# Two-layer decoder trunk: the first expert contraction as one 512-column matmul per upper weight block, its two halves added on VectorE

## The chip, the core and the metric

The kernel runs on one core of a Trainium2 chip. The metric is device time in microseconds of one execution, as the median of several runs: 2294.34 us before (2292.79 to 2294.65 in 3 runs). TensorE multiplies matrices into PSUM, VectorE and ScalarE work on PSUM and SBUF, GpSimd works on SBUF, and SyncE starts the transfers.

## What is computed

The reference is a hybrid decoder with 256 tokens and model width 1024: a Mamba2 SSD mixer in layer 0, an HGRN2 mixer in layer 1, each followed by a PEER feed-forward block, and a last RMSNorm. The change lies in the PEER block:

```python
def one_block(xb):
    q = (xb @ w_query).reshape(nb, PEER_N_HEADS, 2, PEER_D_HALF)
    sc = jnp.einsum('nhcd,hckd->nhck', q, sub_keys)
    top_s, top_i = lax.top_k(sc, PEER_TOPK)
    cand_s = top_s[:, :, 0, :, None] + top_s[:, :, 1, None, :]
    best_s, best_pos = lax.top_k(cand_s.reshape(nb, PEER_N_HEADS, -1), PEER_TOPK)
    idx = ...                     # which 16 of the 128 x 128 experts, per token and head
    gate = jax.nn.softmax(best_s, axis=-1)
    act = gelu(einsum('nhkd,nd->nhk', expert_u[idx], xb))
    return einsum('nhk,nhkd->nd', gate * act, expert_v[idx])
```

The kernel does not gather: it multiplies the tokens with all 16384 rows of `expert_u` (the first expert contraction, stages `u0` and `u1`), takes the gelu of everything, multiplies with a matrix of gates that is zero where an expert was not chosen, and multiplies with all of `expert_v` (stages `v0`, `v1`).

## The kernel before, in words

Weights arrive in the order of the table `STREAM` (L55) as tiles of 128 x 1024 fp32, 512 KB each; a `u` stage has 128 tiles. Four buffers `raw` take the transfers, which SyncE starts one by one as buffers come free (`load`, L338). Every fp32 number is used as the sum of two parts that TensorE takes in its faster fp32r form: ScalarE copies the tile to the upper part `whi` (`hi`, L433), and GpSimd subtracts to get the lower part `wlo` (`lo`, L388, the instruction at L392). The activations were split the same way into `hhi` and `hlo`. TensorE then makes, for each of the 8 blocks of 128 rows of a tile, three products (`split`, L687, the matmul at L697): `whi` with `hhi`, `whi` with `hlo`, `wlo` with `hhi`, each of 256 columns (the tokens), all added up in one PSUM bank. That is 24 matmuls of 256 columns per tile. `project` (L710) runs over the tiles, four per loop round, in PSUM banks 0 to 3, and waits for `evac` before it writes a bank again. ScalarE takes the gelu straight from the bank (`gelu`, L631) to column block t of `big`; that copy empties the bank.

There is no scheduler: each engine has its own instruction list, in the order of the code, and semaphores between them (`hi_done`, `lo_pool`, `mm_done`, `evac`).

While TensorE works through a `u` stage, VectorE chooses the experts (L1374 to L1437): for each of two blocks of 128 tokens and each of 8 heads a **head**, that is the two top-16 searches over 128 scores (`top16`, L1358), the 256 sums of candidates (L1384) and a third top-16 over those; after the eight heads the **index stretch** of the block (L1392 to L1416: type changes, then twice a comparison over 2048 elements at L1403, a product at L1407 and a sum at L1410, then a copy and a subtraction); after both blocks the **bit stretch** (L1420 to L1427), which spells the indices in bits. Column blocks 72 and up of `big` hold the working space of this choice, so from tile 72 (`SCRATCH0`) on ScalarE waits until it is done. At tile 96 (`LISTS_AT` times 4) TensorE transposes the gates in between.

## Time and profile before

| | |
|---|---|
| runs | 2294.34 us median (2292.79 to 2294.65) |
| profiled execution | 2293.73 us, of which the trace spans 2291.9 us |
| TensorE matmul | 2150.5 us busy, 94% of the span |
| GpSimd | 1323.5 us, 58% |
| VectorE | 1159.5 us, 51% |
| ScalarE | 1063.1 us, 46% |
| memory | 345.64 MB moved, 151 GB/s mean |

A busy time is the time in which an engine has at least one instruction under way. Matmuls overlap one another, so the duration of one (about 285 ns for 256 columns) says less than the distance between the starts of two. Of the span, each `u` stage takes about 380 us and each `v` stage about 348 us.

### The profile page before, as it was taken

The numbers are of one execution on the slowest core, as the hardware profiler recorded it, in microseconds if no ns is written. First come the engines' busy times: TensorE is split into PE (matmuls) and PEld (weight loads), VectorE is DVE, ScalarE is ACT, GpSimd is POOL, SyncE is SP. The second block draws the span as 40 slices with busy tenths as digits, with TensorE's granted clock in tenths as the row PEclk, the third lists the DMA queues.
The fourth block names the chain that finished last, engine by engine and source line by source line (L and its number), as shares of the span: only waits on it lengthen the run. The fifth ranks groups of instructions, "written<-read, shape, count | busy, mean of one in ns | idle before, by whom it ended". The sixth has DMA issues, their size and how long they took to land.

```text
span 2291.9 us, 42131 instructions
## 1 busy us (share of the span) xinstructions
PE 2150.5 (94%) x14535; PEld 1978.5 (86%) x14562; DVE 1159.5 (51%) x1857; ACT 1063.1 (46%) x1535; POOL 1323.5 (58%) x648
## 2 busy tenths in 40 slices
PE   6878889999999999999988978999999999999998
PEld 6876889999999888888878968999999988888886
DVE  3988517992000974444434661599400088444444
ACT  3444345444544445555544434544454444555553
POOL 4660657998886035555548515798888802555552
PEclk9988999999999999999999979999999999999999
DMA  4440444555664046666544304455566503666663
GB/s 146 155 146 1 147 129 156 166 169 181 198 197 142 1 140 193 194 194 192 195 128 147 129 20 146 156 167 164 189 194 189 187 1 104 194 192 194 193 194 102
DMA packets 97707, 345.64 MB, mean 151 GB/s; under 512 B 10480, under 2 KB 14064, under 8 KB 97264
## 3 DMA queue, kind: packets, MB, share of 16 engines
q1 hardware_dynamic: 94512, 340.67, 46.8%
q10 hardware_dynamic: 3136, 4.19, 0.7%
q8 instruction: 35, 0.57, 0.1%
q14 instruction: 24, 0.20, 0.0%
HBM read 341.68 MB, written 3.15 MB: 150 GB/s over the span
## 4 chain that ended last, share of the span: by engine, by line
PE 55%; issue 23%; POOL 20%; DVE 1%; ACT 0%; POOLq 0%; another core or an unknown queue 0%; ACTq 0%; DVEq 0%
PE bank L998 30%; POOL wlo L392 20%; PE bank L697 17%; PE bank L977 5%; PE bank L965 2%; PE bank L737 0%; DVE big L1032 0%; POOLq L396 0%; POOLq L391 0%; ACT whi L438 0%; DVE rstd L1030 0%; DVE big L1470 0%; ACT hhi L656 0%; POOL hlo L426 0%; POOL big L410 0%
## 5 line engine op out<-in xcount | busy, mean ns | idle before, releaser
L392 POOL TENSOR_TENSOR wlo<-raw,whi 128x1024 fp32r<-128x1024 f32 x384 | 966.6, 2524 | 428.1 <-ACT whi L438 427.2
L697 PE MATMUL bank<-hhi,whi 128*128 128x256 f32 x3072 | 880.8, 287 | 76.2 <-DVE hlo L1042 33.7
L697 PE MATMUL bank<-hlo,whi 128*128 128x256 f32 x3072 | 875.9, 285 | 0.0
L697 PE MATMUL bank<-hhi,wlo 128*128 128x256 f32 x3072 | 875.5, 285 | 0.0
L438 ACT ACTIVATE whi<-raw 128x1024 fp32r<-128x1024 f32 x640 | 675.5, 1056 | 382.7 <-PE bank L998 333.5
L697 PEld LDWEIGHTS bank<-hhi,whi 128*128 128x128 f32 x3072 | 596.8, 194 | 84.1 <-issue 66.0
L426 POOL TENSOR_TENSOR hlo<-big,hhi 128x256 fp32r<-128x256 f32 x256 | 352.9, 1380 | 515.5 <-ACT hhi L661 515.5
L697 PEld LDWEIGHTS bank<-hlo,whi 128*128 128x128 f32 x3072 | 596.7, 194 | 0.1
L697 PEld LDWEIGHTS bank<-hhi,wlo 128*128 128x128 f32 x3072 | 596.4, 194 | 0.0
L1466 DVE TENSOR_TENSOR wlo<-raw,whi 128x1024 fp32r<-128x1024 f32 x256 | 316.8, 1239 | 367.0 <-ACT whi L438 366.9
L998 PE MATMUL bank<-whi,hhi 128*128 128x512 f32 x1024 | 315.5, 389 | 3.5 <-POOL hlo L426 3.5
L998 PE MATMUL bank<-wlo,hhi 128*128 128x512 f32 x1024 | 315.3, 389 | 0.0
L998 PE MATMUL bank<-whi,hlo 128*128 128x512 f32 x1024 | 315.1, 389 | 0.0
L633 ACT ACTIVATE big<-bank 128x256 f32 x256 | 98.4, 385 | 397.6 <-PE bank L697 397.5
L998 PEld LDWEIGHTS bank<-whi,hhi 128*128 128x128 f32 x1024 | 192.0, 188 | 44.1 <-DVE wlo L1466 4.4
L998 PEld LDWEIGHTS bank<-wlo,hhi 128*128 128x128 f32 x1024 | 192.2, 188 | 40.0
L998 PEld LDWEIGHTS bank<-whi,hlo 128*128 128x128 f32 x1024 | 192.2, 188 | 39.9
L1452 DVE SCALAR_TENSOR_TENSOR raw<-bank,gate_t 128x512 f32<-128x512 f32 x128 | 88.4, 692 | 192.8 <-PE bank L965 188.3
L977 PEld LDWEIGHTS bank<-raw,hhi 128*128 128x128 f32 x1024 | 134.1, 191 | 20.1 <-ACT hhi L656 2.0
L977 PE MATMUL bank<-raw,hhi 128*128 128x128 f32 x1024 | 135.1, 275 | 1.1 <-ACT hhi L656 1.1
L461 ACT ACTIVATE big<-bank 128x256 f32 (+1 forms) x104 | 39.9, 384 | 175.8 <-PE bank L697 175.8
L656 ACT ACTIVATE hhi<-bank 128x512 fp32r<-128x512 f32 x128 | 76.2, 597 | 92.4 <-PE bank L965 91.4
(218 smaller groups left out, 1433.6 us busy)
## 6 DMA issues: line engine op xcount, KB each, us to landing
raw<-w_u SPq DMA_DIRECT2D x256, 512.0 KB, 3.4
raw<-w_v SPq DMA_DIRECT2D x256, 512.0 KB, 4.3
raw<-w_ssd_in SPq DMA_DIRECT2D x40, 512.0 KB, 3.5
raw<-w_q SPq DMA_DIRECT2D x32, 512.0 KB, 3.5
raw<-w_hgrn_in SPq DMA_DIRECT2D x32, 512.0 KB, 3.5
raw<-w_ssd_out SPq DMA_DIRECT2D x16, 512.0 KB, 3.5
raw<-w_hgrn_out SPq DMA_DIRECT2D x8, 512.0 KB, 3.6
big<-keys SPq DMA_DIRECT2D x2, 1024.0 KB, 6.3
```

Source lines behind the costliest of these rows:

```text
L392: nc.gpsimd.tensor_tensor(wlo[:, r, :, :], raw[:, r, :, :], whi[:, r, :, :].bitcast(F32), ALU.subtract).then_inc(lo_pool, 1)
L426: nc.gpsimd.tensor_tensor(hlo[:, r, :], big[:, bass.ds(j, 1), :].rearrange("p a b -> p (a b)"), hhi[:, r, :].bitcast(F32), ALU.subtract).t ...
L438: nc.scalar.activation(whi[:, r, :, :], raw[:, r, :, :], ACT.Copy).then_inc(hi_done, 1)
L461: nc.scalar.activation(dst(t), bank[r][:, 0:T], ACT.Copy).then_inc(evac, 1)
L633: nc.scalar.activation(col(t), bank[r][:, 0:T], ACT.Gelu).then_inc(evac, 1)
L656: nc.scalar.activation(oha[n % 4], bank[4 + n % 2][:, :].rearrange("p (n k) -> p n k", n=4), ACT.Relu).then_inc(oha_done, 1)
L697: ins = nc.tensor.matmul(out, w[:, r, k, :], h[:, k, :], start=start and n == 0, stop=stop and n == 3 * KC - 1, **kw)
L965: nc.tensor.matmul(bank[4 + 2 * c + n % 2][:, :], feat_rows[:, 2 * c + n // 32, n % 32 // 4, :], signs[:, 4 * (n % 4):4 * (n % 4) + 4, :], ...
L977: ins = nc.tensor.matmul(bank[n % 4][:, P * t:P * (t + 1)], oha[n % 4][:, t, :].bitcast(F32), ohb[n % 4][:, t, :], start=True, stop=True)
L998: ins = nc.tensor.matmul(bank[4 + 2 * b + e][:, :], c[:, r, tok], w[:, r, 4 * e:4 * e + 4, :], start=False, stop=True, skip_group_check=True)
L1452: nc.vector.scalar_tensor_tensor(out=ohb[n % 4], in0=bank[6 + n % 2][:, :].rearrange("p (n k) -> p n k", n=4), scalar=0.0, in1=gate_t[:, 4 ...
L1466: nc.vector.tensor_tensor(wlo[:, r, :, :], raw[:, r, :, :], whi[:, r, :, :].bitcast(F32), ALU.subtract).then_inc(lo_dve, 1)
```

## The change

The upper and lower activations come to lie side by side in one tensor `acts` of shape [128, 8, 2, 256], so that one matmul of 512 columns multiplies a block of `whi` with both. The `whi`-`hhi` product and the `whi`-`hlo` product then stand in the two halves of a PSUM bank; the `wlo`-`hhi` products are added to the first half. VectorE adds the halves into `big` (`expert_sum`), which frees the bank (semaphore `usum`), and ScalarE takes the gelu in place in SBUF, three tiles behind. Only the `u` stages are changed. The sums stand at fixed places in VectorE's list: three in every head, two in each index stretch, four in the bit stretch, and in loops after that. TensorE waits for a tile's `wlo` only after the eight wide matmuls.

```diff
-        hhi = sb("hhi", [P, KC, T], F32R)
-        hlo = sb("hlo", [P, KC, T], F32R)
+        acts = sb("acts", [P, KC, 2, T], F32R)
+        hhi, hlo = acts[:, :, 0, :], acts[:, :, 1, :]
...
-                def gelu(t, r, g):
-                    act.wait_ge(mm_done, g + 1)
-                    nc.scalar.activation(col(t), bank[r][:, 0:T], ACT.Gelu).then_inc(evac, 1)
-                stream(f"u{layer}", gelu, 0, SCRATCH0 // RAW)
+                def gelu(t):
+                    act.wait_ge(usum, 128 * layer + t + 1)
+                    nc.scalar.activation(col(t), col(t), ACT.Gelu).then_inc(evac, 1)
+                def experts(a, b):
+                    def body(i):
+                        for r in range(RAW):
+                            hi(FIRST[f"u{layer}"] + RAW * i + r + 2, (r + 2) % RAW)
+                            if not (isinstance(i, int) and i == 0 and r < 3):
+                                gelu(RAW * i + r - 3)
...
+            def experts(layer, a, b):
+                def body(i):
+                    for r in range(RAW):
+                        g = FIRST[f"u{layer}"] + RAW * i + r
+                        pe.wait_ge(hi_done, g + 1)
+                        if isinstance(i, int) and i == 0:
+                            pe.wait_ge(evac, EVAC[f"u{layer}"] + r - BANKS + 1)
+                        else:
+                            pe.wait_ge(usum, 128 * layer + RAW * i + r - BANKS + 1)
+                        for k in range(KC):
+                            nc.tensor.matmul(bank[r][:, :], whi[:, r, k, :], acts[:, k, :, :], start=k == 0,
+                                             stop=k == KC - 1)
+                        pe.wait_ge(lo_pool, POOL_LO[f"u{layer}"] + RAW * i + r + 1)
+                        for k in range(KC):
+                            ins = nc.tensor.matmul(bank[r][:, 0:T], wlo[:, r, k, :], hhi[:, k, :], start=False,
+                                                   stop=True, skip_group_check=True)
+                        ins.then_inc(mm_done, 1)
...
-                project(f"u{layer}", 0, LISTS_AT)
+                experts(layer, 0, LISTS_AT)
...
+                def expert_sum(t, r):
+                    dve.wait_ge(mm_done, FIRST[f"u{layer}"] + t + 1)
+                    out = ...
+                    nc.vector.tensor_reduce(out, bank[r][:, :].rearrange("p (e t) -> p t e", e=2), AX.X,
+                                            ALU.add).then_inc(usum, 1)
...
                     for h in range(PH):
+                        sums()
                         top16(...)
+                        sums()
                         settle()
                         own_step(nc.vector.tensor_tensor(...))
                         settle()
+                        sums()
                         top16(...)
...
                         own_step(nc.vector.tensor_reduce(lst[:, c, b * P:(b + 1) * P], e3, AX.X, ALU.add))
+                        sums()
                         settle()
...
-                ins.then_inc(feat_v, 1)
+                    if f == BITS - 1:
+                        ins.then_inc(feat_v, 1)
+                    if f % 2:
+                        sums()
+                sums()
+                sum_rounds(SCRATCH0 // RAW)
+                sums(RAW)
                 dve.wait_ge(gexp, layer + 1)
```

TensorE, stage `u0`, one tile before (bank 0 of the loop; these six rows are the first of 24 of one pattern):

```order
L697 MATMUL bank0<-hhi,whi 128x256 [waits evac]
L697 MATMUL bank0<-hlo,whi 128x256
L697 MATMUL bank0<-hhi,wlo 128x256
L697 MATMUL bank0<-hhi,whi 128x256
L697 MATMUL bank0<-hlo,whi 128x256
L697 MATMUL bank0<-hhi,wlo 128x256
```

and the same tile and the next one now:

```order
L753 REGISTER_ALU [waits hi_done]
L755 MATMUL bank0<-acts,whi 128x512 [waits usum]
L755 MATMUL bank0<-acts,whi 128x512 x7
L759 MATMUL bank0<-acts,wlo 128x256 [waits lo_pool]
L759 MATMUL bank0<-acts,wlo 128x256 x7
L749 REGISTER_ALU
L753 REGISTER_ALU [waits hi_done]
L755 MATMUL bank1<-acts,whi 128x512 [waits usum]
```

A tile has 16 matmuls in place of 24, and the bank now waits for VectorE (`usum`) where it waited for ScalarE (`evac`).

VectorE, end of the eighth head of a token block and beginning of its index stretch, before (`big`, `small` and `iota` are SBUF tensors):

```order
L1384 TENSOR_TENSOR big<-big 128x256
L1362 MAX small<-big 128x8
L1365 MAX_INDEX big<-small,big 128x8
L1366 MATCH_REPLACE big<-small,big 128x256
L1369 MAX small<-big 128x8
L1372 MAX_INDEX big<-small,big 128x8
L1392 CAST big<-big 128x256
L1393 TENSOR_SCALAR big<-big 128x128
L1394 TENSOR_SCALAR big<-big 128x128
L1396 CAST big<-big 128x256
L1403 TENSOR_TENSOR big<-big,iota 128x2048
L1407 TENSOR_TENSOR big<-big 128x2048
```

and the same place now:

```order
L1419 TENSOR_REDUCE big<-bank 128x256
L1447 TENSOR_TENSOR big<-big 128x256
L1419 TENSOR_REDUCE big<-bank 128x256
L1402 MAX small<-big 128x8
L1405 MAX_INDEX big<-small,big 128x8
L1406 MATCH_REPLACE big<-small,big 128x256
L1409 MAX small<-big 128x8
L1412 MAX_INDEX big<-small,big 128x8
L1456 CAST big<-big 128x256
L1457 TENSOR_SCALAR big<-big 128x128
L1458 TENSOR_SCALAR big<-big 128x128
L1460 CAST big<-big 128x256
```

Two of the new sums (L1419, they read a PSUM bank) stand around the candidate sums of every head, and none in the nine rows behind them. The rest of the index stretch follows at once:

```order
L1467 TENSOR_TENSOR big<-big,iota 128x2048
L1471 TENSOR_TENSOR big<-big 128x2048
L1474 TENSOR_REDUCE small<-big 128x128
L1419 TENSOR_REDUCE big<-bank 128x256
L1467 TENSOR_TENSOR big<-big,iota 128x2048
L1471 TENSOR_TENSOR big<-big 128x2048
L1474 TENSOR_REDUCE small<-big 128x128
L1419 TENSOR_REDUCE big<-bank 128x256
L1478 COPY small<-small 128x8
L1480 TENSOR_TENSOR small<-small 128x128
```

One sum stands behind each group of three long instructions, so the index stretch has two, 12 rows and three rows behind the sum ahead of them.

## Rows read from the trace of the kernel before

**Rows 1.** Windows, layer 0: first eight heads, index stretch, u0 after the bit stretch
```profile
356.30:403.50 47.20, 47.20 (x396) 47.02 (x395) 44.97 (x200) 24.43 (x37) 36.23 (x15) 1.00 0.49 153
403.50:431.60 28.10, 24.73 (x201) 23.94 (x200) 27.71 (x13) 11.51 (x17) 26.93 (x9) 1.00 0.46 148
528.10:740.00 211.90, 209.55 (x1744) 209.08 (x1744) 1.53 (x4) 101.28 (x150) 170.59 (x71) 1.00 0.58 183
```
**Rows 2.** Line L697 in u0 and u1: ns min/median/max, first to last start us
```profile
L697 PE MATMUL bank<-hhi,whi x1024: 277/283/381, 359.0 to 738.3; 128*128 128x256 f32 x171
L697 PE MATMUL bank<-hhi,whi x1024: 278/283/381, 1458.8 to 1837.7; 128*128 128x256 f32 x171
```
**Rows 3.** Chain that ended last: start us, us, engine and line, matmuls (u0, v0)
```profile
646.67 92.16 PE bank L697 x768
827.76 348.46 PE bank L998 x1536
```
**Rows 4.** Lines L1410, L1431, L1443, L1452 of VectorE: ns min/median/max
```profile
L1410 DVE TENSOR_REDUCE small<-big x8: 2286/2286/2289, 413.3 to 1600.4; 128x128 f32<-128x2048 f32 x8
L1431 DVE TENSOR_REDUCE small<-small x2: 420/420/420, 577.8 to 1677.3; 128x16 f32<-128x256 f32 x2
L1443 DVE TENSOR_TENSOR big<-big,bank x128: 677/677/687, 743.2 to 1924.6; 128x512 f32<-128x512 f32 x128
L1452 DVE SCALAR_TENSOR_TENSOR raw<-bank,gate_t x128: 680/692/694, 740.1 to 1922.6; 128x512 f32<-128x512 f32 x128
```
**Rows 5.** Timeline of VectorE, the start of one head and of the next
```profile
369.68 0.47 DVE L1362 MAX8 big<-big 128x8 f32<-128x128 f32 x2
...
375.25 0.47 DVE L1362 MAX8 big<-big 128x8 f32<-128x128 f32 x2
```
**Rows 6.** Timeline of VectorE, first index stretch and the next head's start
```profile
403.54 0.34 DVE L1392 CAST big<-big 128x256 f32<-128x256 uint32 x1
...
404.52 4.37 DVE L1403 TENSOR_TENSOR big<-big,iota 128x2048 f32<-128x2048 f32 x1
408.93 4.38 DVE L1407 TENSOR_TENSOR big<-big 128x2048 f32<-128x2048 f32 x1
...
431.66 0.49 DVE L1362 MAX8 big<-big 128x8 f32<-128x128 f32 x2
```
**Rows 7.** Timeline of GpSimd around that stretch; in brackets its idle time before
```profile
401.33 2.41 POOL L392 TENSOR_TENSOR wlo<-raw,whi 128x1024 fp32r<-128x1024 f32 x1 [0.47 <-ACT whi L438]
...
407.24 24.17 POOL L392 TENSOR_TENSOR wlo<-raw,whi 128x1024 fp32r<-128x1024 f32 x7 [0.50 <-ACT whi L438]
```
**Rows 8.** Lines L1403, L1184 (GpSimd idle), L1384 of VectorE: ns min/median/max
```profile
L1403 DVE TENSOR_TENSOR big<-big,iota x8: 4374/4384/4392, 404.5 to 1591.6; 128x2048 f32<-128x2048 f32 x8
L1184 DVE TENSOR_TENSOR big<-big x8: 1217/1221/1225, 202.0 to 213.4; 128x1024 f32<-128x1024 f32 x8
L1384 DVE TENSOR_TENSOR big<-big x32: 424/468/2678, 359.2 to 1576.6; 128x256 f32<-128x256 f32 x32
```
**Rows 9.** The page's costliest groups: ScalarE's conversions (busy, mean ns, idle before)
```profile
L438 ACT ACTIVATE whi<-raw 128x1024 fp32r<-128x1024 f32 x640 | 675.5, 1056 | 382.7 <-PE bank L998 333.5
```
**Rows 10.** Timeline of VectorE, bit stretch: its start, one long instruction, the last
```profile
504.96 0.42 DVE L1420 CAST big<-small 128x512 uint32<-128x512 f32 x1
...
513.90 2.51 DVE L1426 TENSOR_SCALAR big<-big 128x512 bf16<-128x512 uint32 x1
...
525.58 2.51 DVE L1426 TENSOR_SCALAR big<-big 128x512 bf16<-128x512 uint32 x1
```
**Rows 11.** Timeline of TensorE at the end of u0: last matmul, next one, its wait
```profile
738.54 0.28 PE L697 MATMUL bank<-hhi,wlo 128*128 128x256 f32 x1
739.62 0.81 PE L965 MATMUL bank<-signs,small 128*128 128x512 bf16 x3 [0.80 <-ACT big L633]
```
**Rows 12.** Windows: a pause of TensorE, then its first 2 us of dense work
```profile
227.50:235.50 8.00, 0.08 (x1) 0.01 (x1) 7.93 (x15) 2.14 (x3) 0.00 (x0) 0.80 0.00 0
237.00:239.00 2.00, 2.00 (x10) 1.91 (x10) 0.71 (x1) 1.43 (x2) 1.45 (x1) 0.50 0.03 8
```

In the groups of windows the columns are: from:to, length in us, busy us and instructions of TensorE's matmuls, of its weight loads, of VectorE, of ScalarE, of GpSimd, then the granted TensorE clock (1.00 is 2.4 GHz), the share of the transfer engines and GB/s.

More of the change, by code:

```diff
@@ L221, in trunk @@
         vt_mm = sem("vt_mm")
+        usum = sem("usum")
         sc_mm = sem("sc_mm")
@@ L299, in trunk @@
         halff = work(tkw + 1920, 256, 2)
-        oha = [hhi[:, 2 * r:2 * r + 2, :].rearrange("p a (b k) -> p (a b) k", k=P) for r in range(4)]
+        oha = [acts[:, r, :, :].rearrange("p a (b k) -> p (a b) k", k=P) for r in range(4)]
         ohb = [raw[:, 2 + r // 2, 4 * (r % 2):4 * (r % 2) + 4, :] for r in range(4)]
@@ L629, in _ @@
                 nc.scalar.preload_act_table(ACT.Gelu)
-                def gelu(t, r, g):
-                    act.wait_ge(mm_done, g + 1)
-                    nc.scalar.activation(col(t), bank[r][:, 0:T], ACT.Gelu).then_inc(evac, 1)
-                stream(f"u{layer}", gelu, 0, SCRATCH0 // RAW)
+                def gelu(t):
[7 more added lines that the diff above has]
+                                gelu(RAW * i + r - 3)
+                    if a == 0:
+                        body(0)
+                        a = 1
+                    with act.Fori(a, b) as i:
+                        body(i)
+                experts(0, SCRATCH0 // RAW)
                 act.wait_ge(lists, 2 * layer + 2)
@@ L640, in _ @@
                 act.dma_start(feat_out_t[layer].rearrange("c t f k -> t c f k"), feat).then_inc(feat_out, 16)
-                stream(f"u{layer}", gelu, SCRATCH0 // RAW, 26)
+                experts(SCRATCH0 // RAW, 26)
                 act.wait_ge(lt_v, layer + 1)
@@ L646, in _ @@
                     .then_inc(feat_in, 16)
-                stream(f"u{layer}", gelu, 26)
+                experts(26, 32)
+                for t in range(125, 128):
+                    gelu(t)
                 for n in range(64):
@@ L726, in project @@
                         body(i)
+            def experts(layer, a, b):
[15 more added lines that the diff above has]
+                        ins.then_inc(mm_done, 1)
+                if a == 0:
+                    body(0)
+                    a = 1
+                with pe.Fori(a, b) as i:
+                    body(i)
             def clear():
@@ L954, in _ @@
                 ins.then_inc(lt_mm, 1)
-                project(f"u{layer}", LISTS_AT)
+                experts(layer, LISTS_AT, 32)
                 pe.wait_ge(evac, EVAC[f"u{layer}"] + 128)
@@ L1372, in top16, with sums, sum_rounds @@
                         own_step(nc.vector.max_index(indices[i][:, 8:16], values[i][:, 8:16], spare[i]))
+                def expert_sum(t, r):
+                    dve.wait_ge(mm_done, FIRST[f"u{layer}"] + t + 1)
+                    out = big[:, t, :] if isinstance(t, int) else \
+                        big[:, bass.ds(t, 1), :].rearrange("p a b -> p (a b)")
+                    nc.vector.tensor_reduce(out, bank[r][:, :].rearrange("p (e t) -> p t e", e=2), AX.X,
+                                            ALU.add).then_inc(usum, 1)
+                summed = [0]
+                def sums(n=1):
+                    for _ in range(n):
+                        expert_sum(summed[0], summed[0] % RAW)
+                        summed[0] += 1
+                def sum_rounds(b):
+                    assert summed[0] % RAW == 0
+                    with dve.Fori(summed[0] // RAW, b) as i:
+                        for r in range(RAW):
+                            expert_sum(RAW * i + r, r)
+                    summed[0] = RAW * b
                 for b in range(NB):
@@ L1434, in _ @@
                                         ALU.mult).then_inc(gate_v, 1)
+                sum_rounds(LISTS_AT)
                 dve.wait_ge(lt_mm, layer + 1)
                 nc.vector.tensor_copy(gate_t[:, :], bank[4][:, 0:T]).then_inc(lt_v, 1)
+                dve.wait_ge(feat_out, 16 * layer + 16)
+                sum_rounds(32)
                 dve.wait_ge(lt_v, layer + 1)
```

## The prediction

> **What bounds the kernel now.** I read the busy shares first (TensorE's matmuls cover 94% of the span), then windows over one `u` stage, since only these stages change. During the heads TensorE has no gap, in the index stretch it is busy 24.73 of 28.10 us, and after the bit stretch 209.55 of 211.90 us [rows 1]. So TensorE bounds the stage, with small holes while VectorE works on indices. A `u` stage runs from 359.0 to 738.8 us in layer 0 and from 1458.8 to 1838.2 in layer 1 (the last `whi` product starts half a microsecond before the end [rows 2]), 379.6 us on average. The chain of waits gives TensorE's pace without gaps: 92.16 us for 768 matmuls of 256 columns, so 120.0 ns each, and 348.46 us for 1536 of 512 columns, so 226.9 ns [rows 3]. At 24 x 120.0 = 2.880 us a tile, 128 tiles are 368.6 us; 11.0 us of a stage are waits.
>
> VectorE is the engine to look at next. It is all but full for 171 us of each stage, with work that nobody waits for closely: heads, index stretches, bits. The change puts TensorE's banks behind that work.
>
> **TensorE's tile.** Twice the columns cost 106.9 ns more, so 13 ns of each matmul do not depend on columns. The columns of a tile stay 6144; 8 matmuls and 8 weight loads fewer save 8 x 13 = 105 ns: 8 x 226.9 + 8 x 120.0 = 2.775 us. I take it in full: the wide matmuls have the shape and type of those of `v0`. 128 tiles are 355.2 us, 13.4 less. The 11.0 us of old waits fall as well, as `wlo` is needed 8 x 226.9 = 1.8 us later in a tile and any wait that is left is counted anew below. What weighs against it is the rule of the Trainium skill, "TensorE: Matmul & The Clock Gate", Back-to-back issue gap, that a lone matmul costs its columns plus 2.5 ns: by it the tile would save 20 ns. The step from 120.0 to 226.9 ns contradicts that for this stream, whose every matmul has a weight load.
>
> **The sum's price.** A reduction on VectorE took 2286 ns for 2048 inputs and 420 ns for 256, one input per cycle and a fixed part; that gives 0.69 us for 512. Two-operand instructions that read 512 elements from PSUM, one of them with strides, took 677 and 692 ns [rows 4]. Since successive instructions overlap a little, I count 0.66 us a sum.
>
> **Heads.** A head takes 369.68 to 375.25, so 5.57 us [rows 5], with three sums 7.55. TensorE needs 3 x 2.775 = 8.33 us for the three tiles. That would leave 0.8 us, but one instruction has to share. Two-input instructions of VectorE and those of GpSimd keep each other out: the long ones at L1403 and L1407 take 4.37 us next to GpSimd [rows 6], all eight at L1403 within 18 ns, while 1024 elements took 1.22 us with GpSimd idle [rows 8], so 2048 would be 2.29. The rest, 2.1 us, is waiting for GpSimd's instruction of 2.41 us to end; GpSimd in turn stretches from 2.41 to 24.17 / 7 = 3.45 us [rows 7]. The reduction, with one input, never waited (2286 to 2289). In the heads the candidate sums (L1384) mostly got away with 0.47 us, once with 2.68 [rows 8]; they slide in right behind a GpSimd instruction. GpSimd will be busy 2.41 of 2.775 us, so they end up waiting for its next end, and the 0.8 us are used up: heads run at TensorE's pace, and VectorE makes up no lag in them.
>
> **Index stretch.** This is where the price falls. Time 0 is the end of the last head's third sum. In that rhythm TensorE is then 1.85 us into a tile: a conversion takes 1.06 us [rows 9], so GpSimd starts 1.2 us behind a tile's end and ends 3.6 behind it, 0.8 into the next tile; then candidates 0.35 and sum 0.66. It may finish this tile and three more, until 9.3, and then has no bank. VectorE: search 2.3, type changes 1.0 (403.54 to 404.52 [rows 6]) behind a GpSimd instruction of which 2.2 are left, one more GpSimd instruction 2.4, three long instructions 3 x 2.29, sum 0.66: 15.5. There are no more GpSimd instructions in the way, as ScalarE's conversions now queue behind a gelu that waits for the missing sum. TensorE waits 6.2 us. Its one tile ends at 18.3; the second sum comes 6.9 + 2.4 + 0.66 = 9.9 us behind the first, at 25.4: another 7.1. Copy and subtraction (0.5 us without waits) and the next head follow. First stretch: 13.3 us. The second starts with less lead, and between one and two GpSimd instructions in the way: 8.4 to 11.8, I take 10, + 7.1 = 17.
>
> **Bit stretch.** 504.96 to 528.1, of which I take 16 us for port waits: an instruction on 512 elements takes 2.51 us where the type change ahead of it took 0.42 [rows 10], and about eight did. With four sums, and a GpSimd instruction in the way of every second pair, it takes 14 us against 11.1 for four tiles; with the copy ahead, 4.5 us of waits.
>
> **Sum.** 13.3 + 17 + 4.5 = 35 us of waits per stage. At the end TensorE waited 0.80 us for the last gelu [rows 11]; now a sum stands between, 0.75 us more. New stage: 355.2 + 35 + 0.75 = 391.0, against 379.6: 11.4 us longer, 22.8 for both. The profiled execution took 2293.73 us, so 2316.5; the runs' median lies 0.6 above it: **2317 us**. At nothing I cost: gelu (ScalarE is busy half the time, and reads SBUF three tiles late), the transfers (3.4 us landing, as before), the strided `hhi`, and the later sums: from tile 56 VectorE has 2.775 us for each 0.66. No change is at 23.7 us of waits.
>
> **Bounds.** If no port wait came about, the first stretch would be 1.5 + 4.8 = 6.3 and all three about 15 us. If all of before stayed (28.1 us a stretch and 23.1 for bits, plus sums), the chain to the 56th sum would be 1.4 + 133.2 + 2 x 29.4 + 25.7 = 219 us where 58 tiles take 161: 58 us. Long pauses also let TensorE's clock fall: behind a pause of 8 us it ran at 0.50, 1.2 GHz, in its first 2 us of dense work [rows 12]. Where a bank is missing anyway that hides; at most 2.5 us per stage stay in the range.
>
> **Rivals.** *Faster:* ports are mostly free. A waiting TensorE leaves GpSimd nothing to do, and the candidate sums show that VectorE can slip into gaps. With 15 us of waits a stage takes 371.0, so 8.6 less, and the time is 2277. It decides where the waits are below 23.7, that is, if the type changes and the first long pair meet no GpSimd instruction at all. Against it: all eight long instructions at L1403 waited [rows 8]. 0.13. *Much slower:* every port wait of before stays: 355.2 + 58 + 0.75 = 414, 2 x 34.4 more, 2363. For it speaks that all eight of those waited; against it, that GpSimd runs out of tiles. 0.12. *TensorE saves only the lone matmul's fixed part:* tile 2.86, 366.1 + 34.6 + 0.75 = 401.5, 2338 us; the rows of `v0` speak against it. 0.03. [...] That the matmuls are not merged is excluded by the order of instructions.
>
> **Numbers.** My forecast keeps 0.72, with 24 to 46 us of waits. Within 0.2% of before (4.6 us, about what a measurement of this kernel can tell) lie waits of 21 to 26 us, the low edge of the forecast: 0.09. Faster: 0.14, the first rival and little else. Slower: 0.77. The range takes waits from 17 to 49 us, 6.6 less and 25.4 more per stage: 2281 to 2345; outside lie half of the first rival and most of the second.
>
> **What would show it.** Right: from the bit stretch on, 2.775 us between tiles; sums of about 0.69 us; in each index stretch two pauses of TensorE of 5 to 12 and about 7 us that end with a sum; no pause in the heads. Wrong: sums above 1 us (then the heads are VectorE's, and all is slower); long instructions at 2.29 us throughout and index stretches under 19 us (the faster rival); pauses in the heads; or tiles at 2.86.

## The result and the profile after

| | median of the runs | lowest to highest | runs |
|---|---|---|---|
| before | 2293.57 us | 2291.28 to 2294.65 | 4 |
| with the change | 2322.38 us | 2321.91 to 2325.48 | 4 |

The ratio is 1.0129, with a 95% interval of 1.0115 to 1.0143: the change makes the kernel 29 us slower. The forecast was 2317 us, in a range of 2281 to 2345.

The span of the profiled execution grew from 2291.9 to 2320.7 us. The waits of TensorE over the whole program come first (who waits for whom; us in total, times, longest):

```profile
PE bank L755 <- DVE big L1419: 46.5, 10, 6.4
...
PE bank L1005 <- ACT big L634: 2.7, 2, 1.4
```

L755 is the merged product of the upper weights and L1419 the new sum. Ten pauses, five in each `u` stage, are nearly all of the idle time that the change has brought. Where in the stage they lie is told by the same windows as in [rows 1], and by two more around the first index stretch (the columns are those given there):

```profile
356.30:403.50 47.20, 47.20 (x280) 41.84 (x280) 39.01 (x137) 25.68 (x36) 40.39 (x17) 1.00 0.51 170
403.50:431.60 28.10, 28.10 (x163) 24.71 (x162) 27.27 (x89) 13.73 (x21) 24.20 (x11) 1.00 0.56 186
429.90:452.80 22.90, 12.58 (x60) 10.62 (x59) 22.54 (x16) 3.12 (x6) 7.53 (x3) 0.80 0.28 92
452.80:458.00 5.20, 5.20 (x19) 4.34 (x19) 5.10 (x19) 3.00 (x6) 4.13 (x2) 0.57 0.12 21
560.00:750.00 190.00, 190.00 (x1091) 167.21 (x1090) 50.38 (x72) 95.10 (x140) 158.88 (x67) 1.00 0.58 193
```

In the heads TensorE has no gap (47.20 of 47.20 us, and again up to 431.6), and behind the bit stretch it has none either (190.00 of 190.00; before, 209.55 of 211.90). In the index stretch it is busy for 12.58 of 22.90 us, while VectorE is busy for 22.54. The clock column fell as well: 0.80 in the stretch and 0.57 in the 5 us behind it, which are partly at the lower level, 1.2 GHz.

The lines of the new and the moved instructions (ns min/median/max, first to last start in us). The first two rows answer to [rows 2]: L755 is given for each `u` stage.

```profile
L755 PE MATMUL bank<-acts,whi x1024: 389/393/796, 358.6 to 749.2; 128*128 128x512 f32 x171
L755 PE MATMUL bank<-acts,whi x1024: 387/393/797, 1474.0 to 1864.9; 128*128 128x512 f32 x171
```

```profile
L1419 DVE TENSOR_REDUCE big<-bank x256: 668/691/693, 361.8 to 1866.4; 128x512 f32 x68, 128x256 f32<-128x512 f32 x60
L1447 DVE TENSOR_TENSOR big<-big x32: 414/1570/2569, 365.7 to 1631.5; 128x256 f32<-128x256 f32 x32
L1467 DVE TENSOR_TENSOR big<-big,iota x8: 2280/2286/2293, 435.3 to 1646.6; 128x2048 f32<-128x2048 f32 x8
L1471 DVE TENSOR_TENSOR big<-big x8: 2291/3318/4349, 437.6 to 1649.0; 128x2048 f32<-128x2048 f32 x8
```

A stage now runs from 358.6 to about 750.5 and from 1474.0 to about 1866.2 (the last upper product starts 1.3 us ahead of the end of the lower ones): 391.9 and 392.2 us, against 379.6 on average before. The sum takes 0.69 us. L1005 is the matmul behind the last gelu of a stage (1.35 us in each). L1447 is the addition of the candidates in the heads, L1467 and L1471 are the long pair of the index stretch (in [rows 8] L1447 is L1384 and L1467 is L1403): the candidates went from a median of 468 ns to 1570, and L1467 fell from 4384 to 2286.

The chain itself is read from two timelines of the first index stretch: VectorE first (start us, us, engine and line, what it does).

```profile
427.01 0.69 DVE L1419 TENSOR_REDUCE big<-bank 128x256 f32<-128x512 f32 x1
...
429.98 2.45 DVE L1456 CAST big<-big 128x256 f32<-128x256 uint32 x1
...
432.74 2.48 DVE L1460 CAST big<-big 128x256 f32<-128x256 uint32 x1
435.26 2.29 DVE L1467 TENSOR_TENSOR big<-big,iota 128x2048 f32<-128x2048 f32 x1
437.58 2.29 DVE L1471 TENSOR_TENSOR big<-big 128x2048 f32<-128x2048 f32 x1
439.91 2.29 DVE L1474 TENSOR_REDUCE small<-big 128x128 f32<-128x2048 f32 x1
442.11 0.68 DVE L1419 TENSOR_REDUCE big<-bank 128x256 f32<-128x512 f32 x1
...
445.02 4.35 DVE L1471 TENSOR_TENSOR big<-big 128x2048 f32<-128x2048 f32 x1
...
451.61 0.68 DVE L1419 TENSOR_REDUCE big<-bank 128x256 f32<-128x512 f32 x1
```

Now TensorE in the same stretch, with its idle time in brackets, and then the end of `u0` ([rows 11] before):

```profile
431.33 2.00 PE L755 MATMUL bank<-acts,whi 128*128 128x512 f32 x8
...
434.13 2.00 PE L755 MATMUL bank<-acts,whi 128*128 128x512 f32 x8
...
442.85 3.78 PE L755 MATMUL bank<-acts,whi 128*128 128x512 f32 x8 [5.77 <-DVE big L1419]
...
452.35 3.78 PE L755 MATMUL bank<-acts,whi 128*128 128x512 f32 x8 [4.55 <-DVE big L1419]
```

```profile
751.85 1.04 PE L1005 MATMUL bank<-signs,small 128*128 128x512 bf16 x4 [1.35 <-ACT big L634]
```

From the start of the sum at 427.01 to that of the next at 442.11 it takes VectorE 15.1 us, and the third comes 9.5 us later. Without a pause TensorE needs 2.79 us for a tile (2.80 between the rounded starts 431.33 and 434.13), so it runs out of its four banks and restarts at 442.85 and at 452.35, each time 0.06 us behind the end of a sum. The eight wide matmuls behind a pause take 3.78 us instead of 2.00, at the lower clock. Whether that costs time is the question of one of the experiments.

### The profile page after: what moved, and what is told of

The parts are those of the page before. It is cut to its first block, busy times and chain, and to the rows that moved or that the text cites. A ratio compares the mean times of both kernels' runs of the same rounds, so it can differ in the third digit from the quotient of the medians.

```text
span 2320.7 us, 38563 instructions
## 1 busy us (share of the span) xinstructions
PE 2149.5 (93%) x12514; PEld 1887.3 (81%) x12514; DVE 1302.3 (56%) x2113; ACT 1069.2 (46%) x1535; POOL 1291.9 (56%) x648
## 4 chain that ended last, share of the span: by engine, by line
PE 74%; DVE 21%; issue 2%; POOL 1%; ACT 1%; DMA 0%; SPq 0%; DVEq 0%; POOLq 0%; ACTq 0%
PE bank L1038 30%; PE bank L755 13%; PE bank L713 12%; PE bank L759 7%; PE bank L1017 5%; PE bank L1005 2%; DVE big L1419 2%; DVE big L1447 2%; DVE big L1181 2%; POOL wlo L393 1%; DVE big L1412 1%; DVE big L1405 1%; DVE big L1471 1%; DVE big L1406 1%; PE bank L833 1%
## 5 line engine op out<-in xcount | busy, mean ns | idle before, releaser
L427 POOL TENSOR_TENSOR acts<-big,acts 128x256 fp32r<-128x256 f32 x256 | 352.5, 1378 | 523.1 <-ACT acts L677 523.0
L755 PE MATMUL bank<-acts,whi 128*128 128x512 f32 x2048 | 528.1, 401 | 46.6 <-DVE big L1419 46.5
L1038 PE MATMUL bank<-whi,acts 128*128 128x512 f32 x2048 | 547.8, 389 | 3.4 <-POOL acts L427 3.4
L755 PEld LDWEIGHTS bank<-acts,whi 128*128 128x128 f32 x2048 | 377.0, 193 | 117.7 <-DVE big L1419 44.6
L1038 PEld LDWEIGHTS bank<-whi,acts 128*128 128x128 f32 x2048 | 384.2, 188 | 84.0 <-DVE wlo L1540 4.4
L713 PE MATMUL bank<-acts,whi 128*128 128x256 f32 x2048 | 386.1, 291 | 60.0 <-DVE acts L1082 33.7
L1419 DVE TENSOR_REDUCE big<-bank 128x512 f32 (+1 forms) x256 | 175.2, 686 | 406.4 <-PE bank L759 405.4
L713 PEld LDWEIGHTS bank<-acts,whi 128*128 128x128 f32 x2048 | 332.3, 199 | 64.2 <-issue 63.1
L1038 PE MATMUL bank<-wlo,acts 128*128 128x512 f32 x1024 | 315.3, 389 | 0.0
L759 PEld LDWEIGHTS bank<-acts,wlo 128*128 128x128 f32 x2048 | 285.3, 194 | 20.9
L713 PE MATMUL bank<-acts,wlo 128*128 128x256 f32 x1024 | 296.4, 289 | 0.0
L759 PE MATMUL bank<-acts,wlo 128*128 128x256 f32 x2048 | 290.5, 286 | 0.0
L1038 PEld LDWEIGHTS bank<-wlo,acts 128*128 128x128 f32 x1024 | 192.2, 188 | 40.0
L713 PEld LDWEIGHTS bank<-acts,wlo 128*128 128x128 f32 x1024 | 204.0, 199 | 0.0
```

Of the source, the lines that this page charges most:

```text
L427: nc.gpsimd.tensor_tensor(hlo[:, r, :], big[:, bass.ds(j, 1), :].rearrange("p a b -> p (a b)"), hhi[:, r, :].bitcast(F32), ALU.subtract).t ...
L713: ins = nc.tensor.matmul(out, w[:, r, k, :], h[:, k, :], start=start and n == 0, stop=stop and n == 3 * KC - 1, **kw)
L755: nc.tensor.matmul(bank[r][:, :], whi[:, r, k, :], acts[:, k, :, :], start=k == 0, stop=k == KC - 1)
L759: ins = nc.tensor.matmul(bank[r][:, 0:T], wlo[:, r, k, :], hhi[:, k, :], start=False, stop=True, skip_group_check=True)
L1038: ins = nc.tensor.matmul(bank[4 + 2 * b + e][:, :], c[:, r, tok], w[:, r, 4 * e:4 * e + 4, :], start=False, stop=True, skip_group_check=True)
L1419: nc.vector.tensor_reduce(out, bank[r][:, :].rearrange("p (e t) -> p t e", e=2), AX.X, ALU.add).then_inc(usum, 1)
```

## The experiments

**Theory.** The merge makes TensorE faster; the sum takes this back and more. What the sum costs is not its 0.69 us but where it stands: banks come free in the order of VectorE's instructions, so any stretch in which VectorE does something else for longer than the banks last becomes idle time of TensorE. **Rivals:** the slow clock behind the pauses is the price; or the merge gains nothing; or the sums crowd VectorE by their sheer number.

Each run was compared with runs of the kernel before on the same chip. Medians in us, and the ratio to the kernel before with its interval:

| kernel | median | ratio |
|---|---|---|
| merge without sum | 2264.95 | 0.9881 (0.9864 to 0.9897) |
| sum without merge | 2341.93 | 1.0216 (1.0199 to 1.0233) |
| the change, six more sums in and behind each index stretch | 2282.66 | 0.9954 (0.9937 to 0.9970) |
| the change, TensorE kept busy in four of its five pauses | 2321.16 | 1.0122 (1.0105 to 1.0138) |
| the change, eight banks | 2306.76 | 1.0057 (1.0040 to 1.0073) |
| eight banks and more sums | 2269.92 | 0.9898 (0.9881 to 0.9914) |
| four banks, narrow tiles in the index stretches | 2275.89 | 0.9921 (0.9904 to 0.9938) |
| eight banks, more sums, a sum behind every bit | 2272.51 | 0.9915 (0.9901 to 0.9928) |
| the same, bits stored two rounds later | 2264.45 | 0.9874 (0.9859 to 0.9889) |
| narrow tiles, bits stored two rounds later | 2273.83 | 0.9917 (0.9904 to 0.9931) |

### The two halves of the change, each alone

The merge alone; the sums are gone, and gelu reads the lower half of the bank:

```diff
-                    act.wait_ge(usum, 128 * layer + t + 1)
-                    nc.scalar.activation(col(t), col(t), ACT.Gelu).then_inc(evac, 1)
+                    act.wait_ge(mm_done, g + 1)
+                    nc.scalar.activation(col(t), bank[r][:, 0:T], ACT.Gelu).then_inc(evac, 1)
...
                 def sums(n=1):
-                    for _ in range(n):
-                        expert_sum(summed[0], summed[0] % RAW)
-                        summed[0] += 1
+                    pass
```

> The wide matmuls alone. The whi-hlo half of the bank is left unread, so the lower activations are missing from the first contraction; ScalarE takes the gelu from the first half as it did before and frees the bank; VectorE has no sums. Theory (the merge is worth its full 8 x 13 ns a tile and ends the waits for wlo, and all of the loss comes from the sums in VectorE's list): a u stage takes 128 x 2.79 us + 1 to 3 us of waits, 358 to 361 us, against 379.6 before; the time is 2252 to 2260. Rival 1 (merging saves only the fixed part of a lone matmul): 366 us and the old waits, 2285 to 2293. Rival 2 (the wide matmuls themselves bring waits): no faster than before.

Measured: 2264.95 us, 27.1 less than the 2292.02 of the kernel before beside it, and 5 above the range that was expected. The direction is the theory's, the gain is smaller than it had. (This run leaves the product with the lower activations out of the result.) A `u` stage takes 364.2 us, 15.4 less than before. Of that 128 x (2.880 - 2.793) = 11.1 us are the shorter tile; the rest are fewer waits, to which the later wait for `wlo` belongs as well, and that was not tried by itself. TensorE still waited 4.8 us in `u0`, now for the lower weights, and two lines of this run tell why (L1443 and L1447 are the long pair here; ns min/median/max):

```profile
L1443 DVE TENSOR_TENSOR big<-big,iota x8: 2291/4406/4436, 407.8 to 1581.1; 128x2048 f32<-128x2048 f32 x8
L1447 DVE TENSOR_TENSOR big<-big x8: 4357/4372/4381, 410.1 to 1585.6; 128x2048 f32<-128x2048 f32 x8
```

Without the pauses for sums GpSimd is busy again (24.57 of the 25 us from 405.0 on), and 14 of the 16 instructions of the pair wait for it: all eight at L1447, and all at L1443 but the first one of each layer, behind a type change that took 2.45 us or more. Before the change all 16 waited [rows 6, 8]; in the profile after only four do, every second one at L1471. So the 2.29 us that L1467 takes there are no gain of the change: most of them are there because TensorE's pause leaves GpSimd nothing to do.

The sum alone; a tile has its 24 matmuls of 256 columns back, in the two halves of the bank:

```diff
-                            nc.tensor.matmul(bank[r][:, :], whi[:, r, k, :], acts[:, k, :, :], start=k == 0,
-                                             stop=k == KC - 1)
+                            for e in range(2):
+                                nc.tensor.matmul(bank[r][:, T * e:T * (e + 1)], whi[:, r, k, :], acts[:, k, e, :],
+                                                 start=k + e == 0, stop=True, skip_group_check=True)
```

> The sums alone: TensorE makes its two whi products as two matmuls of 256 columns again, into the two halves of the bank; all else as in the change, the sum on VectorE too. Theory: TensorE needs 2.88 us a tile, and VectorE's list decides in the choice of experts, so a stage takes 128 x 2.88 = 368.6 us + 32 to 35 us of waits = 401 to 404 us, 9 to 12 more than the change; the time is 2340 to 2347. Rival (the loss comes from the wide matmuls): near before or faster than the change, 2290 to 2320.

Measured: 2341.93 us, as the theory had it. So the sum costs about 50 us without the merge and 57 with it (2322.38 against 2264.95), and the merge brings 27 us without the sum and 20 with it. The rival that the merge gains nothing is out. Both halves were needed to see that a gain of 20 to 27 us was there and was paid for twice over.

### More sums where VectorE is long away

The number of sums in all stays the same; six of them are taken earlier, in and behind each index stretch:

```diff
                     own_step(nc.vector.tensor_copy(halff, half))
+                    sums()
                     settle()
...
                             iota[:, 0:TOPK].unsqueeze(1).to_broadcast([P, PH * TOPK, TOPK]), ALU.is_equal))
+                        sums()
                         settle()
...
                             e4, e4, topf[:, :, c, :].unsqueeze(2).to_broadcast([P, PH, TOPK, TOPK]), ALU.mult))
+                        sums()
                         settle()
...
                                             .to_broadcast([P, PH, TOPK]), ALU.subtract).then_inc(lists, 1)
+                    sums()
```

(The two in the middle stand in a loop that runs twice.)

> The change with six more sums in each index stretch: one behind the type changes, one behind each long comparison and product, one at the end. Nothing is taken from VectorE. Theory (the place of the sums starves TensorE, two sums in 25 us where four banks cover 11): the pauses of 4 to 6 us go, a stage takes 362 to 372 us, and the time is 2260 to 2282, below before. Rival (VectorE has too much work in all, wherever the sums stand): the pauses only move, 2310 to 2325.

Measured: 2282.66 us, 0.7 above what was expected, 39.7 less than the change and 0.46% below the kernel before. TensorE's waits for the sum in `u0` fell from 23.6 us to 8.9. The same number of sums of the same length, in another order, turns a loss into a small gain: it is their place that costs, not their number. The rival of the crowded VectorE is out.

### Is the slow clock the price?

TensorE gets matmuls of zeros while it waits (24 to 28 ahead of tiles 28, 29, 54 and 55 and 10 ahead of tile 56, in a bank that the stage does not use). That covers four of the five pauses of the change; the fifth lies ahead of tile 58 and stays empty:

```diff
+IDLE_WORK = {28: 24, 29: 28, 54: 26, 55: 28, 56: 10}
...
+                        if isinstance(i, int):
+                            for _ in range(IDLE_WORK.get(RAW * i + r, 0)):
+                                nc.tensor.matmul(bank[6][:, :], zero[:, 0:P], zero[:, :], start=True, stop=True,
+                                                 skip_group_check=True)
```

> The change with 24 to 28 idle matmuls (10 at the last) on zeros into an unused bank ahead of the five tiles that the change makes wait, so that TensorE's clock has no pause to fall in. Theory: behind the pauses tiles run at 1.2 GHz, and of that only the last one of each stretch, 2.3 us, is not covered by the next pause; the time falls by 5 to 14 us to 2308 to 2317. Rival 1 (the slow tiles are wholly hidden): 2320 to 2325. Rival 2 (the slow tiles are the loss, all 10 us a stage of them): 2300 to 2304.

Measured: 2321.16 us, the same as the change within the noise. The window of the first index stretch, the tile behind the second pause and the one that follows it, and the sums ahead of the two restarts (columns as above):

```profile
429.90:452.80 22.90, 22.21 (x115) 14.74 (x116) 22.59 (x17) 3.91 (x5) 8.59 (x4) 1.00 0.37 112
```

```profile
453.73 2.12 PE L760 MATMUL bank<-acts,whi 128*128 128x512 f32 x8 [0.36 <-DVE big L1432]
...
456.64 2.00 PE L760 MATMUL bank<-acts,whi 128*128 128x512 f32 x8
```

```profile
443.51 0.68 DVE L1432 TENSOR_REDUCE big<-bank 128x256 f32<-128x512 f32 x1
...
453.00 0.68 DVE L1432 TENSOR_REDUCE big<-bank 128x256 f32<-128x512 f32 x1
```

The granted clock is 1.00 where it was 0.80, and the wide matmuls take 2.12 us instead of 3.78. Yet the sums come 9.49 us apart, as without this (442.11 to 451.61, 9.50): the first tile that ends sooner waits longer for the next sum. VectorE sets the pace up to that sum, and the lower clock of this tile hides in it.

The second slow tile does not hide, since no pause follows it. The change, and then this run at the bits:

```profile
457.46 1.99 PE L755 MATMUL bank<-acts,whi 128*128 128x512 f32 x8
...
554.47 2.11 PE L755 MATMUL bank<-acts,whi 128*128 128x512 f32 x8 [2.44 <-DVE big L1419]
```

```profile
553.77 3.65 PE L760 MATMUL bank<-acts,whi 128*128 128x512 f32 x8 [2.53 <-DVE big L1432]
```

From the restart to the next tile it takes 5.11 us in the change (452.35 to 457.46) and 2.91 here (453.73 to 456.64). Measured from the first tile of the stage, TensorE stays 2.2 us ahead of the change up to tile 57 (2.6 in `u1`), as the theory of this run had it. In the second stretch nothing is won in this way, as the next tile waits for a sum of the bits in both. Ahead of tile 58 both have a pause of 2.4 to 2.5 us; behind it the wide matmuls run at 2.11 us in the change and at 3.65 here (granted clock 1.00 and 0.52), and 1.5 us of the lead are lost. What is left is 0.6 us in `u0` (391.3 us) and 0.9 in `u1` (391.3). So the time is that of the first rival, but its mechanism is not: a slow tile was removed in one place and came in another. As the main price the slow clock is out: 2.2 to 2.6 of some 34 us of waits in a stage hung on it in the first stretch. That it costs nothing is not shown; a run without any slow tile was not made.

### A longer lead

All eight banks take turns instead of four, so TensorE may be eight tiles ahead of the sums; gelu follows seven tiles behind:

```diff
-                    for r in range(RAW):
-                        g = FIRST[f"u{layer}"] + RAW * i + r
+                    for m in range(8):
+                        r = m % RAW
+                        g = FIRST[f"u{layer}"] + 8 * i + m
...
-                            pe.wait_ge(usum, 128 * layer + RAW * i + r - BANKS + 1)
+                            pe.wait_ge(usum, 128 * layer + 8 * i + m - 8 + 1)
...
-                            nc.tensor.matmul(bank[r][:, :], whi[:, r, k, :], acts[:, k, :, :], start=k == 0,
+                            nc.tensor.matmul(bank[m][:, :], whi[:, r, k, :], acts[:, k, :, :], start=k == 0,
```

> The change with eight PSUM banks in place of four in the u stages (gelu seven tiles late in place of three); the sums stand where the change has them. Theory (the loss is the time by which VectorE's list of the choice is longer than the tiles that TensorE may be ahead): four more tiles of lead are 4 x 2.79 = 11.2 us less waiting in a stage, 381 us in place of 392, and the time is 2297 to 2305. Rival 1 (the loss belongs to each pause by itself, and eight banks, 22 us, cover an index stretch): 2255 to 2275. Rival 2 (banks are not what TensorE waits for): 2318 to 2325.

Measured: 2306.76 us, 1.8 above the theory's range, 15.6 less than the change and 14 more than the kernel before beside it. The `u` stages became 6.2 and 6.8 us shorter, where 11 were expected of each; the other 3 us lie between `v0` and `u1` (see below). The first index stretch keeps one pause of two (5.08 us at 457.52), the second keeps both (6.43 and 4.51): the first stretch has spent the four more tiles of lead, and the heads give VectorE no time to earn them back. The waits in `u0` are 18.7 us instead of 23.6. With the denser sums as well:

> Eight banks and the six more sums in each index stretch. Theory: of the 14 us of waits and slow tiles that more sums alone left in a stage, 11 go: 360 to 364 us a stage, 2258 to 2268 in all. Rival (VectorE's work as a whole is the bound, and a lead only puts it off): 2275 to 2285, as with four banks.

Measured: 2269.92 us, 2 above what was expected, and faster than both kernels. One pause per stage is left, at the bits: VectorE first, with two sums 8.3 us apart, then TensorE.

```profile
554.66 0.68 DVE L1426 TENSOR_REDUCE big<-bank 128x256 f32<-128x512 f32 x1
...
563.00 0.68 DVE L1426 TENSOR_REDUCE big<-bank 128x256 f32<-128x512 f32 x1
```

```profile
563.74 3.78 PE L762 MATMUL bank<-acts,whi 128*128 128x512 f32 x8 [4.20 <-DVE big L1426]
```

### No sum where none can be had

In the rounds around the two index stretches and in the bit stretch (24 of 128 tiles) a tile keeps its 24 narrow matmuls and needs no sum; gelu reads the bank as before:

```diff
+NARROW = (6, 7, 14, 15, 16, 17)
...
+                            if wide(at):
+                                nc.tensor.matmul(bank[r][:, :], whi[:, r, k, :], acts[:, k, :, :], start=k == 0,
+                                                 stop=k == KC - 1)
+                            else:
+                                for e in range(2):
+                                    nc.tensor.matmul(bank[r][:, 0:T], whi[:, r, k, :], acts[:, k, e, :],
+                                                     start=k + e == 0, stop=True, skip_group_check=True)
```

> A mixed form with four banks: the wide matmul and the sum on VectorE in the heads and behind the choice (104 tiles), and 24 matmuls of 256 columns with the gelu straight from PSUM, so no sum, in the index and bit stretches (24 tiles); wlo is waited for late in both. Theory (sums are free in the heads and behind the choice, and cost only in those stretches): 24 x 2.88 + 104 x 2.79 + 5 to 8 us of waits for wlo = 364 to 367 us a stage, 2264 to 2272 in all. Rival (the sums in the heads push the choice out as well): pauses in the heads, or behind the choice at tile 72, 372 us and more, 2280 or above.

Measured: 2275.89 us, 4 above what was expected. In `u0` TensorE waits for no sum in the index stretches and for 1.3 us in all behind the first of them; a wait of 5.0 us is left behind the bits, at 572.80.

### What is left at the bits

The pause of the eight-bank kernel looked like one more gap between two sums. So a sum was put behind every bit, and one behind the copy ahead of them:

```diff
                 step(nc.vector.tensor_copy(whole, idx))
+                sums()
...
-                    if f % 2:
-                        sums()
-                sums()
+                    sums()
```

> Eight banks and the denser sums of the run before, with one more sum behind the copy of the indices and one behind every bit (7 instead of 3) in place of one behind every second bit. In the run with eight banks and denser sums TensorE waits for VectorE once in each u stage, 4.20 us at the bit stretch (563.74), the same again in u1. Theory (the time is lost where the gap between two sums in order is longer than the lead of the banks): both waits go, 8.4 us less than its 2269.9, so 2259 to 2264 us and a ratio to the kernel before of 0.986 to 0.988; TensorE's waits for sums in u0 fall to under 0.5 us. Rival (what is left is set by the weight stream, the conversions or their queues, so that the 4.2 us are found again as a wait for upper or lower weights right behind): 2267 to 2272 us, ratio 0.989 to 0.991, with waits for whi or wlo of some 4 us in the stage.

Measured: 2272.51 us, no gain (the intervals of the two ratios overlap), half a microsecond above the rival's numbers. TensorE's waits grew from 4.2 to 7.2 us, and the profile still puts them down to a sum. ScalarE's timeline shows another releaser, of the rival's kind, a conversion that is late:

```profile
560.75 1.28 ACT L653 ACT_TABLE_LOAD   x1
571.21 0.41 ACTq L655 DMA_DIRECT2D feat<-big  x1
571.90 1.06 ACT L439 ACTIVATE whi<-raw 128x1024 fp32r<-128x1024 f32 x1 [9.87 <-DVE big L1505]
```

```profile
573.09 3.77 PE L762 MATMUL bank<-acts,whi 128*128 128x512 f32 x8 [6.56 <-DVE big L1426]
```

ScalarE stands for 9.87 us until the last bit (L1505) is written, since the store of the bits (L655) lies ahead of its next conversion of upper weights. The matmul at 573.09 starts 0.13 us behind the end of that conversion (571.90 + 1.06), not behind the sum that its row names: of the sums, that tile (74, with eight banks) needs the one of tile 66, which ended at 564.81. More sums among the bits end the bits later (at 571.2 us; without them at 568.9), so ScalarE, and with it TensorE, waits longer. The next kernel moves the store two rounds down in ScalarE's order:

```diff
+                experts(SCRATCH0 // RAW, SCRATCH0 // RAW + 2)
                 act.wait_ge(feat_v, layer + 1)
                 act.dma_start(feat_out_t[layer].rearrange("c t f k -> t c f k"), feat).then_inc(feat_out, 16)
-                experts(SCRATCH0 // RAW, 26)
+                experts(SCRATCH0 // RAW + 2, 26)
```

> The run before it with a sum behind every bit, and the store of the bits (a wait of ScalarE for the last bit, then one transfer) issued two rounds, 8 tiles, later in ScalarE's order. In that run ScalarE stands at this wait from 562.0 to 571.9, its next conversion of upper weights starts at 571.90, and TensorE, which has waited 6.56 us, restarts at 573.09. Theory (the pause is ScalarE's wait, which lies ahead of the conversions, and not the sum that the profile names): both waits of 7.2 us per u stage shrink to under 1.5 us, some 12 us less than its 2272.5, so 2257 to 2263 us, ratio to the kernel before 0.985 to 0.988. Rival (the sums between the bits hold TensorE): no change, 2269 to 2275 us, with a pause of 4 to 7 us left in the bit stretch.

Measured: 2264.45 us, 8 less, 1.5 above the theory's range and far from the rival's. This is the fastest of the kernels that leave nothing out, 1.26% below the kernel before, and as fast as the merge without any sum (2264.95). The later store is no part of the merge and was not tried on the kernel before; there TensorE waits for the upper weights once in `u0`, for 1.5 us. What is left of the waits (3.2 and 4.5 us in the two stages, where under 1.5 was expected) comes from VectorE:

```profile
563.68 2.50 DVE L1504 TENSOR_SCALAR big<-big 128x512 uint32<-128x512 uint32 x1
566.22 2.47 DVE L1506 TENSOR_SCALAR big<-big 128x512 bf16<-128x512 uint32 x1
568.61 0.68 DVE L1427 TENSOR_REDUCE big<-bank 128x256 f32<-128x512 f32 x1
569.21 0.41 DVE L1504 TENSOR_SCALAR big<-big 128x512 uint32<-128x512 uint32 x1
569.65 0.43 DVE L1506 TENSOR_SCALAR big<-big 128x512 bf16<-128x512 uint32 x1
```

ScalarE converts on, GpSimd gets its tiles, and a bit takes 4.97 us beside GpSimd (2.50 + 2.47) where it takes 0.84 without (0.41 + 0.43). In the mixed form the store was moved in the same way:

> The mixed form (narrow tiles, without sums, in the index stretches; four banks), with the store of the bits issued two rounds later in ScalarE's order. In the mixed form as it ran TensorE waited 5.0 and 4.9 us at the bit stretch (572.80), where ScalarE had stood for 7.1 us ahead of a conversion until the last bit. Theory: both go, some 9 to 10 us less than its 2275.9, so 2264 to 2268 us, ratio to the kernel before 0.988 to 0.990; what is left of TensorE's waits in a stage is about 1.5 us. Rival (the change of form itself stalls there, a narrow tile behind a wide one): no change, 2273 to 2278 us.

Measured: 2273.83 us, some 2 less (the intervals overlap), where 9 to 10 were expected. The pause at 572.80 is gone, so it was ScalarE's wait and not the change of form; but now the bits run at 5.1 us each beside GpSimd, the first sums behind them come late, and a pause of 3.8 us stands at 580.21. The number is the rival's, its mechanism is not.

## Why the prediction was right, and where its terms were off

The forecast was 391.0 us for a stage, of which 0.75 lie behind its last product; the 391.9 and 392.2 measured end at that product, so they stand against 390.2. The mechanism was forecast as it came: TensorE runs out of banks in the index stretches and at the bits, and restarts behind sums. The sum of the waits is nearer than its parts, which is luck in part. Term by term:

- **Tile: 2.775 us forecast, 2.793 measured** (22 tiles from 460.25 to 521.70, without a pause). The saving of 13 ns of each matmul that goes with its weight load is there: 87 ns a tile against 105 forecast. Over 128 tiles the difference is 2.3 us per stage. By the rule of the Trainium skill, "TensorE: Matmul & The Clock Gate", Back-to-back issue gap, which the page gives for an isolated matmul, the tile would have saved 20 ns and taken an estimated 2.86 us; in this stream, where each matmul has its own weight load, the measurement decides against it.
- **Sum: 0.69 us forecast, 0.691 median measured.**
- **Heads: TensorE's pace and no pause.** Right: 47.20 of 47.20 us busy. The candidate addition waits about 1.1 us for GpSimd (median 1570 ns against 468 [rows 8]); 0.8 was forecast.
- **First index stretch: 15.5 and 9.9 us between the sums, 15.1 and 9.5 measured.** The order of events was also as forecast: the port waits moved from the long pair (L1467 at 2286 ns) to the two type changes ahead of it (2.45 and 2.48 us), as GpSimd runs out of tiles. The one GpSimd instruction of 2.4 us that the second interval was given is the wait of the second L1471 (4.35 us): the first late sum releases a gelu, and with it a conversion and GpSimd.
- **Waits: 35 us per stage forecast, 34.4 measured**, which is 391.9 less 128 x 2.793 = 357.5. As idle time it is less, 23.6 us; most of the rest is tiles at the lower clock. By place it was 13.3 forecast and 15.0 measured in the first index stretch, 17 and 13.4 in the second, 4.5 and 5.3 at the bits, taking the time between the starts of tiles less 2.793. The errors cancel. Tiles 53 to 57 of `u0`:

```profile
521.70 2.00 PE L755 MATMUL bank<-acts,whi 128*128 128x512 f32 x8
531.08 3.78 PE L755 MATMUL bank<-acts,whi 128*128 128x512 f32 x8 [6.43 <-DVE big L1419]
540.67 3.75 PE L755 MATMUL bank<-acts,whi 128*128 128x512 f32 x8 [4.42 <-DVE big L1419]
546.19 2.10 PE L755 MATMUL bank<-acts,whi 128*128 128x512 f32 x8
549.08 2.00 PE L755 MATMUL bank<-acts,whi 128*128 128x512 f32 x8
```

- **Second stretch, 3.6 us too much.** It was to start with less lead and to meet more of GpSimd. Its first pause cost 6.6 us (521.70 to 531.08), against 5.9 in the first stretch and 10 forecast.
- **The lower clock, put at nothing in the sum.** In the first stretch 2.3 us of the 15.0 are the tile behind the second pause (5.11 us from 452.35 to 457.46), which no wait covers. The 2.5 us kept in the range for the clock were about right for this place. The other slow tiles end at a sum that comes no sooner for them, as forecast.
- **End of the stage: 0.75 us more forecast.** The wait grew by 1.35 - 0.80 = 0.55 us, and the way from the last product to the first matmul of `v0` by 0.8 (88.9 to 89.7).

The forecast was 5.4 us low in all; against the profiled execution (2322.5 us) it was 6.0. The two stages up to their last products grew by 24.9 us where 21.3 were forecast, which is 3.6 of it. Most of the rest lies from the last product of `v0` to the first of `u1`: 282.6 us before and 285.4 after. No change touches that part, and TensorE waits there as long as before (it is idle for 42.4 us in both), but its granted clock is 0.93 before and 0.91 after: the same matmuls at the lower level for longer. In the other kernels the part takes from 282.4 (eight banks, clock 0.93) to 286.5 us (eight banks and more sums, 0.90). Why the clock differs there stays open, and differences of 2 to 4 us between these kernels can come from it.

The faster rival (port waits gone) came partly true in its mechanism and not in its result: the first long pair did run free, but behind two type changes of 2.5 us. The rival with every port wait left is what the runs without pauses show (4406 ns in the middle at the first of the pair, 4372 at the second), only there GpSimd is busy because TensorE is.

## What to carry to other kernels

When a result needs one more step before its buffer is free, price the step by the longest stretch in which its engine does something else, not by its own duration: here sums of 0.69 us cost 34 us of waits per stage, and the same sums spread out, with a deeper ring of buffers and the store moved, left 5.7 (363.2 less 357.5), a sixth of that. Before spreading further, look at what the producer's other suppliers wait for, since a pause that a profile puts down to one engine can belong to a third one whose instructions are queued behind a wait. And test each half of such a change alone: a gain of 20 to 27 us was in it all along.

## What the runs showed of the hardware that was not expected

- What a TensorE that restarts at the lower clock costs depends on what comes next. Eight wide matmuls took 3.78 us behind a pause against 2.12 without one. Where another sum was waited for behind them, nothing was lost (9.50 and 9.49 us between restarts); where none was, the tile was 2.2 us longer, and the lead that this cost could still be lost at the next pause.
- Which VectorE instructions wait for GpSimd follows from who has work at that moment: the same product of 2048 elements took 4.36 to 4.38 us at each of its eight places without the sums, and 2.29 to 4.35 us in the change, where TensorE pauses; a bit's two instructions took 0.84 us or 4.97. The reduction never waited (2285 to 2286 ns in the index stretch). By the Trainium skill, "SBUF — State Buffer", SBUF: two separate sides, a VectorE instruction that uses the shared pair of ports is blocked until a GpSimd instruction that took the pair first has ended; the waits of about 2.1 us beside GpSimd instructions of 2.4 us agree.
- So relief is partly taken back: at the bits of the last two runs, the pause of TensorE that was removed let GpSimd run on, and VectorE was slower at just the place where its sums were needed.
